# Delta-rule stage: half-width levels of the chunk inverse, the first inverse on GpSimd, and a rearranged end for the samples

### Which function is being tuned?

```python
def gated_delta_rule(q, k, v, g, beta, s0):
    B, T, H, DK = q.shape
    C = DN_CHUNK if T >= DN_CHUNK else T
    n = -(-T // C)
    pad = n * C - T

    def prep(a):
        a = jnp.pad(a.astype(F32), ((0, 0), (0, pad)) + ((0, 0),) * (a.ndim - 2))
        a = a.reshape((B, n, C) + a.shape[2:])
        return jnp.moveaxis(a, (1, 3), (0, 2))

    qc, kc, vc, gc, bc = prep(q), prep(k), prep(v), prep(g), prep(beta)
    gcum = jnp.cumsum(gc, axis=-1)
    ii = jnp.arange(C)
    incl = ii[:, None] >= ii[None, :]
    strict = ii[:, None] > ii[None, :]
    diff = gcum[..., :, None] - gcum[..., None, :]
    decay = jnp.where(incl, jnp.exp(jnp.where(incl, diff, 0.0)), 0.0)
    kb = kc * bc[..., None]
    a_mat = jnp.where(strict, jnp.einsum('...id,...jd->...ij', kb, kc) * decay, 0.0)
    eye_plus = a_mat + jnp.eye(C, dtype=F32)
    u = lax.linalg.triangular_solve(eye_plus, vc * bc[..., None], left_side=True, lower=True, unit_diagonal=True)
    w = lax.linalg.triangular_solve(eye_plus, kb * jnp.exp(gcum)[..., None], left_side=True, lower=True, unit_diagonal=True)
    qk = jnp.where(incl, jnp.einsum('...id,...jd->...ij', qc, kc) * decay, 0.0)
    qg = qc * jnp.exp(gcum)[..., None]
    kg = kc * jnp.exp(gcum[..., -1:] - gcum)[..., None]
    glast = jnp.exp(gcum[..., -1])

    def step(S, xs):
        u_i, w_i, qk_i, qg_i, kg_i, gl_i = xs
        v_new = u_i - jnp.einsum('bhck,bhkv->bhcv', w_i, S)
        o = jnp.einsum('bhck,bhkv->bhcv', qg_i, S) + jnp.einsum('bhij,bhjv->bhiv', qk_i, v_new)
        S = S * gl_i[..., None, None] + jnp.einsum('bhck,bhcv->bhkv', kg_i, v_new)
        return S, o

    S, o = lax.scan(step, s0.astype(F32), (u, w, qk, qg, kg, glast))
    o = o.transpose(1, 0, 3, 2, 4).reshape(B, n * C, H, v.shape[-1])[:, :T]
    return o, S
```

### What does the change do?

In every level but a tile's last one, only the 32 of 64 columns on which the level acts are computed: `left` picks them from T and from the mask, the two products write 32 packed columns (`low`), and the mask and the subtraction work on 128x128 elements in place of 128x256. The first inverses of tiles 2, 3 and 4 go from VectorE to GpSimd, whose order changes: `scaled(0)` and `scaled(1)` come ahead of `queries(2)`. ScalarE's `swapped(3)` comes later. At the end, the key rows and the query rows of the samples lie beside each other in one tile `wq`, and their products with the states are issued as one set over the four quadrants of the array; half of them come ahead of `to_state(7)` and half ahead of `turn_out(2)`. The masked copies `vm` are still half on VectorE and half on ScalarE, but go to another buffer, so that they need not wait for the queries; norms and the state update are reordered, and each quarter of the samples' state is stored as soon as it is there.

```diff
-    OUT_BANK = [2, 3, 1, 4, 5]
+    OUT_BANK = [2, 3, 1, 6, 7]
...
-        vm = xcf[0:R, 0:NB * W].rearrange("p (b n) -> p b n", b=NB)
+        vm = m.raw[0:R, 0, 0:NB * W].rearrange("p (b n) -> p b n", b=NB)
+        VD = NB // 2
         gsp, bsp, gbc, egb = [xcf[:, x * W:(x + 1) * W] for x in range(4)]
         dm = xcf[:, 4 * W:6 * W].rearrange("p (s n) -> p s n", s=2)
-        wm = xcf[:, NB * W:NB * W + M4 * NB * 72].rearrange("p (m n) -> p m n", m=M4)
-        qgm = m.yT[:, 2 * M4:3 * M4, :]
+        WQ = NB * (P + TS)
+        wq = xcf[:, xcf.shape[1] - M4 * WQ:].rearrange("p (m n) -> p m n", m=M4)
+        of_b = wq.rearrange("p m (b x) -> p m b x", x=P + TS)
+        SU = [0, 2, 3, 1]
...
+        HC = C // 2
+
+        def left(a, l):
+            if len(a.shape) == 2:
+                return a.rearrange("p (b z s) -> p b z s", z=2, s=1 << l)[:, :, 0, :]
+            return a.rearrange("p q (b z s) -> p q b z s", z=2, s=1 << l)[:, :, :, 0, :]
+
+        def low(a, l):
+            return a.rearrange("p (b s) -> p b s" if len(a.shape) == 2 else "p q (b s) -> p q b s", s=1 << l)
...
-            sp.wait_ge(ss_ok, M4)
-            for mm in range(M4):
+            for k, mm in enumerate(SU):
+                sp.wait_ge(ss_ok, k + 1)
...
+            def first_inverse(i):
+                y = r3(Y[:, i % 4, :])
+                pool.wait_ge(bt_ok, i + 1)
+                if i == PT:
+                    pool.wait_ge(u_ps, 1)
+                G_.tensor_tensor(y, r3(bt[:, i % 4, :]), spread8(m.levelC[:, 0, :]), ALU.mult).then_inc(y1_ok, 1)
+                pool.wait_ge(y1_ok, i + 1)
+                G_.tensor_tensor(y, spread8(m.identC[:, :]), y, ALU.subtract).then_inc(y0_ok, 1)
...
-            link(G_.memset(Sd[:, :, :].rearrange("p m v -> p (m v)"), 0.0))
+            G_.memset(Sd[:, :, :].rearrange("p m v -> p (m v)"), 0.0).then_inc(zero_ok, 1)
+            scaled(0)
+            scaled(1)
             queries(2)
             spreads(3)
-            scaled(0)
-            scaled(1)
+            first_inverse(2)
             queries(3)
             spreads(4)
-            link(G_.memset(qgm, 0.0))
-            G_.memset(wm[:, :, :], 0.0).then_inc(zero_ok, 1)
+            first_inverse(3)
+            pool.wait_ge(qk_ok, PT)
+            G_.memset(wq, 0.0).then_inc(zero_ok, 1)
             scaled(2)
             scaled(3)
             scaled(4)
+            first_inverse(PT)
...
-                else:
-                    swapped(2 + x // 2)
+                if x == 2:
+                    swapped(2)
             pair_decay(PT)
             query_decay(PT)
+            swapped(3)
...
             square(3)
+            root(3)
             act.wait_ge(v_ok, C2 + 1)
-            act.wait_ge(qg_ok, TILES)
-            for b in range(NB // 2, NB):
+            for b in range(VD, NB):
                 nc.scalar.activation(vm[:, b, :], vf[0:R, :], ACT.Copy, scale=m.bmask[0:R, b:b + 1]).then_inc(vm_a, 1)
-            root(3)
+            act.wait_ge(so_ps, C2 + 1)
+            nc.scalar.copy(o(PT)[0:R, :].rearrange("p (m e v) -> p e m v", e=2, v=HD), PS[half[1], 4:6, 0:HW].rearrange("p e (m v) -> p e m v", v=HD)).then_inc(o_ok, 1)
+            square(PT)
             out_T(2)
-            act.wait_ge(so_ps, C2 + 1)
-            nc.scalar.copy(o(PT)[0:R, :].rearrange("p (m e v) -> p e m v", e=2, v=HD), PS[0:R, 6:8, 0:HW].rearrange("p e (m v) -> p e m v", v=HD)).then_inc(o_ok, 1)
-            square(PT)
             root(PT)
...
                 for h in range(2):
                     dve.wait_ge(lp_ps, lv(i, l, h))
+                    if l < LAST[i]:
+                        V.tensor_tensor(low(Pmq[:, i % 2, :, h, 0:HC], l), low(PS[:, bank(i, h), 0:M4 * HC].rearrange("p (q n) -> p q n", n=HC), l),
+                                        left(m.levelC[:, l, :], l).unsqueeze(1).to_broadcast([P, M4, HC >> l, 1 << l]), ALU.mult).then_inc(lp_ok, 1)
+                        continue
...
-                    y = Yq[:, i % 4, :, h, :] if l == LAST[i] else Tq[:, i % 2, :, h, :]
                     dve.wait_ge(lt_ps, lv(i, l, h))
+                    if l < LAST[i]:
+                        y = left(Tq[:, i % 2, :, h, :], l)
+                        V.tensor_tensor(y, y, low(PS[:, bank(i, h), 0:M4 * HC].rearrange("p (q n) -> p q n", n=HC), l), ALU.subtract).then_inc(lt_ok, 1)
+                        continue
...
-                elif x in (1, 3):
-                    first_inverse(2 + x // 2)
-                elif x == 7:
-                    first_inverse(PT)
...
+            norm(2, 1)
             new_state(7)
-            norm(2, 1)
+            norm(3, 0)
             r = slice(0, R)
             dve.wait_ge(so_ps, C2)
             dve.wait_ge(ws_ps, C2 + 1)
...
             V.tensor_tensor(vf[r, :].rearrange("p (m e v) -> p e m v", e=2, v=HD), U[r, PT % 2, :].rearrange("p (m e v) -> p e m v", e=2, v=HD),
                             PS[r, 4:6, 0:HW].rearrange("p e (m v) -> p e m v", v=HD), ALU.subtract).then_inc(v_ok, 1)
             dve.wait_ge(v_ok, C2 + 1)
-            dve.wait_ge(qg_ok, TILES)
-            V.tensor_tensor(vm[:, 0:NB // 2, :], vf[r, :].unsqueeze(1).to_broadcast([R, NB // 2, W]),
-                            m.bmask[r, 0:NB // 2].unsqueeze(2).to_broadcast([R, NB // 2, W]), ALU.mult).then_inc(vm_v, 1)
-            norm(3, 0)
+            V.tensor_tensor(vm[:, 0:VD, :], vf[r, :].unsqueeze(1).to_broadcast([R, VD, W]),
+                            m.bmask[r, 0:VD].unsqueeze(2).to_broadcast([R, VD, W]), ALU.mult).then_inc(vm_v, 1)
             norm(3, 1)
-            for mm in range(M4):
-                dve.wait_ge(sn_ok, 2 * mm + 2)
-                dve.wait_ge(su_ps, mm + 1)
+            norm(PT, 0)
+            dve.wait_ge(sn_ok, DNH)
+            for k, mm in enumerate(SU):
+                dve.wait_ge(su_ps, k + 1)
                 V.tensor_tensor(Sn[:, mm], Sn[:, mm], PS[:, mm, :].rearrange("p (b v) -> p b v", v=HD), ALU.add).then_inc(ss_ok, 1)
-            norm(PT, 0)
-            norm(PT, 1)
+                if k == 0:
+                    norm(PT, 1)
...
-                            last = MM(PS[half[c], bank(i, h), q * C:(q + 1) * C], bt[half[h], i % 4, at], T[half[h], i % 2, at], start=True, stop=True)
+                            t_at = T[half[h], i % 2, at]
+                            if l < LAST[i]:
+                                last = MM(low(PS[half[c], bank(i, h), q * HC:(q + 1) * HC], l), bt[half[h], i % 4, at], left(t_at, l), start=True, stop=True)
+                            else:
+                                last = MM(PS[half[c], bank(i, h), q * C:(q + 1) * C], bt[half[h], i % 4, at], t_at, start=True, stop=True)
...
-                                last = MM(PS[half[h], bank(i, c), q * C:(q + 1) * C], Yq[half[c], i % 4, q, h, :], Pmq[half[c], i % 2, q, h, :], start=True, stop=True)
+                                last = MM(PS[half[h], bank(i, c), q * HC:(q + 1) * HC], Yq[half[c], i % 4, q, h, :], Pmq[half[c], i % 2, q, h, 0:HC], start=True, stop=True)
...
-            to_state(7)
-            turn_out(2)
+
+            def sample_states(mm):
+                for b in range(NB):
+                    for e in range(2):
+                        for s in range(2):
+                            at = slice(b * P + s * R, b * P + (s + 1) * R)
+                            last = MM(PS[half[s], 4 + e, mm * HD:(mm + 1) * HD], wq[half[e], mm, at], Ss[half[e], b, mm, :],
+                                      start=(mm == 0 and b == 0), stop=False, skip_group_check=True)
+                return last
+
             pe.wait_ge(ss_in, 32)
             pe.wait_ge(w_ok, PT + 1)
             pe.wait_ge(u_ok, PT + 1)
-            for mm in range(M4):
-                for b in range(NB):
-                    for e in range(2):
-                        last = MM(PS[0:R, 4 + e, mm * HD:(mm + 1) * HD], wm[half[e], mm, b * R:(b + 1) * R], Ss[half[e], b, mm, :], start=(b == 0), stop=(b == NB - 1))
-            last.then_inc(ws_ps, 1)
             pe.wait_ge(qg_ok, PT + 1)
-            pe.wait_ge(o_ok, C2)
-            pe.wait_ge(s_ok, C2)
-            for mm in range(M4):
-                for b in range(NB):
-                    for e in range(2):
-                        last = MM(PS[0:R, 6 + e, mm * HD:(mm + 1) * HD], qgm[half[e], mm, b * R:(b + 1) * R], Ss[half[e], b, mm, :],
-                                  start=(mm == 0 and b == 0), stop=False, skip_group_check=True)
-            last.then_inc(qs_ps, 1)
-            pe.wait_ge(qs_ps, 1)
+            sample_states(0)
+            sample_states(1)
+            to_state(7)
+            sample_states(2)
+            sample_states(3).then_inc(ws_ps, 1)
+            turn_out(2)
+            pe.wait_ge(ws_ps, C2 + 1)
             pe.wait_ge(v_ok, C2 + 1)
             for e, mm, _ in blocks[::2]:
-                last = MM(PS[0:R, 6 + e, mm * HD:(mm + 1) * HD], qk[0:R, PT, blk(e, mm)], vf[0:R, head(e, mm)], start=False, stop=True, skip_group_check=True)
```

(41 more changed lines are left out.)

### What did one profiled run look like?

The page is one execution under the profiler, slowest core; times in us unless marked ns, Lnnn a source line. Parts: engine busy times, 40 slices in busy tenths (PEclk is TensorE's granted clock), DMA queues, the critical chain, the costliest instruction groups (busy, mean ns, idle before and its releaser), DMA issues. The chain is left out here.

```text
span 1051.1 us, 20861 instructions
## 1 busy us (share of the span) xinstructions
PE 943.8 (90%) x7946; PEld 618.7 (59%) x7946; DVE 454.4 (43%) x943; ACT 316.2 (30%) x713; POOL 274.0 (26%) x398
## 2 busy tenths in 40 slices
PE   6899999999799978989699998996499999999795
PEld 5456777777566756877455664454355655455441
DVE  2240000002757258786568773337532233334237
ACT  4100000000666223233467733101022232323244
POOL 6000000042100257800345523000222243343212
PEclk9899999999999989999599998997599998899898
DMA  9975642623830037000744252935689999999983
GB/s 319 353 269 213 221 165 93 136 77 90 283 112 7 1 59 174 3 4 7 191 119 126 74 179 85 312 151 219 261 319 381 399 385 389 380 374 379 371 293 102
DMA packets 90506, 212.15 MB, mean 202 GB/s; under 512 B 31730, under 2 KB 54954, under 8 KB 76510
## 3 DMA queue, kind: packets, MB, share of 16 engines
q1 hardware_dynamic: 77666, 187.36, 52.1%
q0 software_dynamic: 9984, 20.15, 6.0%
q10 hardware_dynamic: 2756, 3.27, 0.9%
HBM read 254.83 MB, written 33.95 MB: 275 GB/s over the span
## 5 line engine op out<-in xcount | busy, mean ns | idle before, releaser
L592 PE MATMUL PS<-hT,wring 128*128 128x288 f32 x256 | 83.6, 408 | 0.0
L2847 DVE COPY mixT<-PS 128x128 f32<-128x128 f32 x49 | 14.3, 291 | 159.3 <-PE PS L2537 159.3
L593 PE MATMUL PS<-hT,wring 128*128 128x288 f32 x256 | 83.0, 406 | 0.0
L2423 POOL DMA_INDIRECT ys_dram<-late,ids x47 | 43.4, 924 | 144.5 <-ACT late L2648 118.2
L2417 POOL DMA_INDIRECT mixT<-h_dram,ids x49 | 46.9, 957 | 109.8 <-DVE ids L2814 91.2
L2518 PE MATMUL PS<-ring,mixT 128*64 128x256 f32 x304 | 71.9, 391 | 2.2 <-DVE mixT L2833 2.2
L2519 PE MATMUL PS<-ring,mixT 128*64 128x256 f32 x304 | 71.9, 392 | 0.0
L2518 PEld LDWEIGHTS PS<-ring,mixT 128*64 128x64 f32 x304 | 42.7, 142 | 32.6 <-issue 11.7
L2451 PE MATMUL PS<-late,mixT 128*128 128x512 f32 x128 | 57.6, 611 | 1.8 <-PEq L2933 1.8
L592 PEld LDWEIGHTS PS<-hT,wring 128*128 128x128 f32 x256 | 48.3, 190 | 17.1 <-DVE xc L203 2.6
L593 PEld LDWEIGHTS PS<-hT,wring 128*128 128x128 f32 x256 | 48.7, 190 | 13.4
(11 more groups left out here) (585 smaller groups left out, 2169.3 us busy)
## 6 DMA issues: line engine op xcount, KB each, us to landing
ring<-in_expert_w_gate_dram SPq DMA_DIRECT2D x27, 1024.0 KB
ring<-in_expert_w_up_dram SPq DMA_DIRECT2D x27, 1024.0 KB
ring<-in_expert_w_down_dram SPq DMA_DIRECT2D x27, 1024.0 KB
late<-in_w_ada_dram SPq DMA_DIRECT2D x8, 2048.0 KB
mod_r<-in_expert_w_gate_dram SPq DMA_DIRECT2D x9, 1024.0 KB
mod_r<-in_expert_w_up_dram SPq DMA_DIRECT2D x9, 1024.0 KB
mod_r<-in_expert_w_down_dram SPq DMA_DIRECT2D x9, 1024.0 KB
late<-in_expert_w_gate_dram SPq DMA_DIRECT2D x7, 1024.0 KB
```

What stands on the lines that cost most here:

```text
L592: MM(PS[:, b, 0:HALF], lhs, hT[:, k, 0:HALF], **s)
L593: last = MM(PS[:, b + 1, 0:HALF], lhs, hT[:, k, HALF:NTOK], **s)
L2423: pool.indirect_dma_start(m.ys_dram.ap(), bass.IndirectOffsetOnAxis(ap=ids[:, 1, j:j + 1], axis=0), yr(n), None, bounds_check=LAST_ROW, oo ...
```

### What were the times without the change?

| What | Value |
|---|---|
| time, median of 3 runs | 1053.37 us (1052.97 to 1055.17) |
| time of the profiled execution | 1052.62 us |
| span in the profile | 1051.1 us |
| mean granted clock of TensorE | 0.936 |
| TensorE busy | 943.8 us (90%) |
| VectorE busy | 454.4 us (43%) |
| ScalarE busy | 316.2 us (30%) |
| GpSimd busy | 274.0 us (26%) |

### What was expected?

Barriers separate the stages, so delta-stage savings, from the TensorE, VectorE and ScalarE ring and a serial tail, should carry through: 5.5 + 1 + 6 = 12.5 us, from 1053.4 to about 1041 us, range 1035 to 1049.

### Did it help?

The edit saved 0.73% of the run time.

The changed kernel takes 1043.51 us (median of 8 runs, 1038.33 to 1045.70) where the kernel before takes 1051.65 us (8 runs, 1045.08 to 1057.14): a ratio of 0.9927, 95% interval 0.990 to 0.9954, or 5 to 10 us less. The profiled execution took 1044.61 us with a span of 1042.7 us, against 1052.62 and 1051.1 us.

The account below looks back on a forecast made before the run.

Parts of the forecast that it names:

- 5.5 from half-width levels: Delta stage's levels: masks and subtractions at half width save 5 to 6 us over eight pair levels and the samples' one.
- the end's 6 us: Delta stage's serial tail: faster sample products, earlier new values and masks, and stores issued per quarter take 6 us off.
- the other 6.5 us: Delta stage ahead of its tail: 5.5 us from half-width levels plus 1 us from first inverses leaving VectorE.
- 3.5 forecast: Delta stage's tail: new values and masks of the samples come some 3.5 us earlier.
- 0.6 to 0.7 us a level on the ring: Each two-tile level: VectorE does 1.1 us less, some overlapping TensorE, so 0.6 to 0.7 us comes off the engines' waiting cycle.
- 0.28 forecast: Levels' mask or subtraction on VectorE: about 0.28 us at half width, from 0.415 us.
- the products would gain little from narrow columns: Levels' TensorE products: still 64 instructions with as many weight loads, 1.25 us, so little gain expected.
- The 1 us of the first inverses: First inverses leave VectorE, mostly from where it waited for TensorE anyway: 1 us saved.
- the opposite forecast: Delta stage: saturated GpSimd delivers first inverses late, slows VectorE, low clock lasts longer; 1057 us, chance of slower 0.03.

### Why the prediction held within its range, and where its parts were wrong

The forecast was 1041 us, 12.5 us less: 5.5 from half-width levels, 1 from the first inverses on GpSimd, 6 from the new end. Measured was 1043.51 us, 7.7 us less by the ratio 0.9927 (5 to 10 us). That this lies inside the range of 1035 to 1049 us owes something to its width: the end's 6 us came, of the other 6.5 us almost nothing was left. The forecast also started from 1053.4 us, the median of three runs, where eight give 1051.65.

**The main cause is the new end.** From the last products with the prompt's state to the attention stage the kernel took 27.34 us before and 20.90 us after, 6.4 us less. With the new end alone, all levels at full width, this stretch took 20.49 us and the kernel 1044.41 us, a ratio of 0.9943 (0.9921 to 0.9965), which is most of the gain. With the levels and first inverses changed and the old end it took 27.31 us, and the kernel 1046.25 us, a ratio of 0.9962 (0.9933 to 0.9991).

**The end's 6 us was right, and so was what ends it.** SyncE issues eight stores one after another, and the next stage opens 1.4 to 1.5 us after the last issue: 506.47 to 507.93 us before, 497.06 to 498.51 us after. Held back until all four additions were done, the stores cost 3.4 us (24.27 against 20.90 us); the rest, 3.1 us, comes from the earlier products and masks. The masks began 4.5 us earlier (3.5 forecast), but the update after them ran at 1.2 GHz and took 7.09 us. The forecast did not ask how long the issues themselves take: they fill 6.3 us from the first addition on, so a faster update gives little. With needless products on TensorE that kept it at 2.4 GHz the update took 3.65 us and the end still 20.93 us; with four of the eight stores on ScalarE besides, it fell to 19.64 us.

**"0.6 to 0.7 us a level on the ring" is the step that failed.** The ring is TensorE, VectorE and ScalarE waiting for one another in each level of the inverse. The operation's price was right (0.285 us, 0.28 forecast), the share of it on the ring was not. In the levels of the first two tiles TensorE has other work between a level's two products, the preparation of later tiles, and goes from the first product to the second without having waited for the mask; a shorter mask only makes VectorE idle (10.8 us ahead of all masks in place of 4.4). With the new end in both and the same clock in this stretch, from the second level's product on, full width took 81.24 us (104.07 less 22.83) and half width, first inverses on VectorE, 79.37 us (103.60 less 24.23): 1.9 us for eight levels, where some 5 were forecast for them. All of it lies in the three levels that overlap the recurrence (6.86, 6.67 and 6.16 us against 6.22, 6.07 and 5.56), 0.6 us each as forecast; the other five gave nothing in sum. These are single profiles; others with half width from there on and the same clock have 79.26 to 80.16 us. That the products would gain little from narrow columns was right: 1.22 against 1.25 us.

**The 1 us of the first inverses did not come.** With half width and the new end kept and only the inverses put back on VectorE, the kernel took 1043.38 us (ratio 0.9940, 0.9906 to 0.9974), as with them on GpSimd, and all levels together 103.60 us, where three profiles with them on GpSimd have 103.46 to 104.05. They did leave VectorE at a place where it waited anyway, and the ScalarE swap that depends on them came to stand ahead of a copy on the path: 10.52 us from the last level's product of the first pair to the first of the second, against 9.48 before. The forecast looked at the engine that lost work, not at the order of the one that waits for the result. The fear behind the opposite forecast, a saturated GpSimd, did not come true; the two scalings put ahead in its order stand where it had waited 9.4 us before.

**The clock, left out of the sum, took the rest of the levels' gain.** At the start of the levels the granted clock was low (1.2 GHz) for 3.4 us before and 6.8 us after, and the step from the first to the second level's product grew from 7.13 to 9.20 us, which ate what the narrow levels had gained: all levels together took 104.41 us before and 104.05 us after. Why it is low for longer stays open. With the first level back at full width it was low for 6.8 us too, all of it before the first half-width product, so there these products were not the cause. In the update at the end the clock was low as well (7.09 us in place of 3.65), and this cost the stage nothing, as the stores' issues end it. Two needless products in TensorE's wait ahead of the update held the clock at 1.00 through it, and the low stretch after it lasted 20.5 us in place of 30.7. From the attention stage to the end that profile has 540.80 us against 544.19 us in the changed kernel and 543.17 us before, but the profiles of this study differ by as much without such products, so a gain from this is not shown. The Trainium skill, "TensorE: Matmul & The Clock Gate", section "What's actually happening", says that the array is throttled unless activity releases it, with the two levels of 1.2 and 2.4 GHz; the traces agree, with granted clocks of 0.50 after TensorE's waits. The same section says that one kernel counts a different number of matmuls at the low clock from run to run; here profiles with the same code for the levels had 0 or 3.4 us of low clock in the middle of them.

**2.6 us of the two profiles' difference is not the change's.** The stage began at 376.18 us before and 373.56 after, with the same code up to there; over all profiles of this study it began between 371.15 and 376.93 us.

### What carries over to other kernels?

Ask of each operation that gets cheaper which engine reaches the next hand-over last: where TensorE has fill-in work between two products, the vector operation between them can be free already. When an operation moves to another engine, look at the order of the engine that waits for it, since one copy placed a line too early can cost what was won. At a stage's end, count the DMA issues on one queue and when the first can start. And before a difference between two profiles is put down to the code, compare their granted clocks, stretch by stretch.

### What did the runs show of the hardware?

- SyncE takes 0.68 us for each of the stores of the samples' states when it issues them back to back (5.42 us for 8), and 1.45 us pass from its last issue to the first instruction of the next stage. When GpSimd issued four of them, 4.6 us passed. The Trainium skill, "DMA: Bandwidth & Descriptors", section "SWDGE vs HWDGE vs iDMA", says that transfers issued from GpSimd have their descriptors built by software on its cores, and those from SyncE or ScalarE by hardware; that this is the 4.6 us is not shown by a run.
- TensorE products of 64 instructions over four quadrants take 1.22 us at 32 columns and 1.25 us at 64; their weight loads are the same 64.
- A wait of TensorE for the masks, 1.5 us in the changed kernel, was followed by some 30 us at 1.2 GHz, although TensorE was busy 4 to 6 of every 6 us in them; work that nobody needs, placed in the wait, put the fall off by 7.6 us. With the new end alone the same wait was there and the fall came 3 us later than in the changed kernel, so the place of the fall is not fixed by the code.
- VectorE was slower beside GpSimd when both its inputs lay in SBUF: in the kernel before, subtracting 128x512 elements from the identity took 1.64, 1.64, 1.42 and 1.42 us while GpSimd was at work, and the same operation 0.69 us at 450.49 us with GpSimd idle. The Trainium skill, "GPSIMD Engine Reference", section "Specifications", has the two engines share their SBUF interfaces, with contention for VectorE instructions with two SBUF inputs; the trace agrees.
